# Merge phase placed in the branches' program, with y tiles stored as two fp32r parts

### Which function is being tuned?

```python
z = xn @ w_in[l]
zq, zf, zi, zo, zs, zga, zgb = jnp.split(z, IN_SPLITS, axis=-1)
y_hg = hgrn2_branch(zq, zf, zi, zo, lb_all[l], hgrn_onorm_w[l])     # 8 heads of 128
y_rw, v_first = rwkv7_branch(zs, ...)                                # 8 pairs of heads of 64
merged = (jax.nn.sigmoid(zga) * (y_hg @ w_branch_hg[l])
          + jax.nn.sigmoid(zgb) * (y_rw @ w_branch_rw[l]))
h = h + merged @ w_out[l]
hn = rmsnorm(h, norm_ffn_w[l])
h = h + hier_moe(hn, ...)                                            # 32 experts, top 2 of one group
return rmsnorm(h, final_norm_w)
```

### Which lines change?

The merge becomes part of the same block as the branches and continues the same weight ring. Its y tiles are stored by GpSimd as two parts (part 1 the high part, part 0 the rest), and loaded back as such into `y_hi` and `y_lo`, which share their place with `xn_hi` and `xn_lo`. The last pair's y tile isn't stored: VectorE splits it straight into place. In the last pair the 192 gate passes are placed earlier (39 instead of 8 behind the token transposes, 12 + 12 at levels 1 and 2 of the inversion and none at the other levels), and 48 passes of the merge, the HGRN2 halves of merged tiles 0 and 1, stand in the chunk chain and behind it. The output projection waits for four merged tiles at a time instead of all sixteen, and its four groups use two sets of PSUM banks in turn.

```diff
+def store_split(pool, io, y, row, split, count, stored):
+    pool.tensor_copy(y[:, 1, :], y[:, 0, :].bitcast(F32)).then_inc(split, 1)
+    wait_apart(pool, io["pool_waits"], split, count + 1)
+    pool.tensor_tensor(y[:, 0, :], y[:, 0, :].bitcast(F32), y[:, 1, :].bitcast(F32), ALU.subtract).then_inc(split, 1)
+    wait_apart(pool, io["pool_waits"], split, count + 2)
+    pool.dma_start(io["y_split"][bass.ds(row, 1)].rearrange("a p c t -> p (a c) t"), y[:].bitcast(F32)).then_inc(stored, 16)
...
# the last pair on ScalarE
                 split(2)
+                if last:
+                    read_out(1)
                 for lv in range(len(LEVELS)):
...
-                    if lv == 0:
+                    if lv == 0 and not last:
                         read_out(1)
-                    if lv == 1:
+                    if lv == (0 if last else 1):
                         split(3)
                     if lv == 4:
                         read_out(2)
-                        if not last:
+                        if last:
+                            merge_hi(act, keep, 0)
+                        else:
                             split(4)
...
-                if not last:
+                if last:
+                    merge_hi(act, keep, 1)
+                else:
                     split(5)
...
# the last pair on VectorE
-                    if lv == 1:
+                    if lv == (0 if last else 1):
                         split(3)
...
-                if not last:
-                    split(4)
+                split(4)
...
-                if not last:
-                    split(5)
+                split(5)
...
-                tt(y_out[:], y_mid[:], g[:], ALU.mult).then_inc(y_ready, 1)
+                tt(y_out[:, 0, :].bitcast(F32), y_mid[:], g[:], ALU.mult).then_inc(y_ready, 1)
+                if last:
+                    y_f, y_hi = y_out[:, 0, :].bitcast(F32), keep["y_hi"][:, KT - 1, :]
+                    ring_used(dve, ring, BEFORE - 1)
+                    dve.wait_ge(y_ready, PAIRS)
+                    dve.tensor_copy(y_hi, y_f).then_inc(last_hi, 1)
+                    dve.wait_ge(last_hi, 1)
+                    tt(keep["y_lo"][:, KT - 1, :], y_f, y_hi.bitcast(F32), ALU.subtract).then_inc(last_y, 1)
...
# the last pair on TensorE
+                def hg_half(count):
+                    for n in range(at_n[0] - total, min(at_n[0] - total + count, 2 * HG_HALF)):
+                        merge_half(pe, keep, n // HG_HALF, n % HG_HALF)
+                        at_n[0] += 1
...
-                dense(8)
+                dense(39 if last else 8)
...
+                at_level = (0, 12, 12, 0, 0) if last else (6,) * len(LEVELS)
...
-                    dense(6)
+                    dense(at_level[lv])
...
-                    dense(6 if lv < len(LEVELS) - 1 else 0)
+                    dense(at_level[lv] if lv < len(LEVELS) - 1 else 0)
...
+                fill = hg_half if last else dense
                 next_state(0)
-                dense(4)
+                fill(4)
...
-                        dense(3)
+                        fill(3)
...
-                dense(12)
+                fill(12)
...
-                dense(12)
+                fill(12)
...
-                dense(total)
+                fill(total)
...
+def merge_half(pe, keep, f, n):
+    ring, slot, k = keep["ring"], merge_slot(f), n // PASSES
+    if n == 0:
+        ring_ready(pe, ring, keep["ring_before"] + f)
+        pe.wait_ge(keep["mg_y_in"][0], 32)
+        pe.wait_ge(keep["z_read"][f], 1 + (keep["ring_before"] + 1 - f) // 2)
+    w = ring["lo"][slot] if n % PASSES == 2 else ring["hi"][slot]
+    y = keep["y_lo"] if n % PASSES == 1 else keep["y_hi"]
+    pe.matmul(keep["z"][f][:], w[:, k, :], y[:, k, :], start=(n == 0), stop=(n == PASSES * KT // 2 - 1), skip_group_check=True)
...
# the merge on SyncE
+            load_weights(0, merge_slot(0))
+            load_weights(1, merge_slot(1))
+            sp.wait_ge(ring["unit_done"], BEFORE + 2)
+            sp.wait_ge(keep["hg_y_stored"], 16 * HEADS)
+            rows = lambda first, last, part: io["y_split"][first:last, :, part, :].rearrange("a p t -> p a t")
+            for dst, part in ((y_hi, 1), (y_lo, 0)):
+                sp.dma_start(dst[:, 0:half, :].bitcast(F32), rows(0, half, part)).then_inc(y_in[0], 16)
+            sp.wait_ge(keep["rw_y_stored"], 16 * (HEADS - 1))
+            for dst, part in ((y_hi, 1), (y_lo, 0)):
+                sp.dma_start(dst[:, half:KT - 1, :].bitcast(F32), rows(half, KT - 1, part)).then_inc(y_in[1], 16)
+            sp.wait_ge(keep["rw_last_y"], 1)
+            sp.wait_ge(keep["rw_gate_stored"], keep["rw_gates"])
+            for f in range(2):
+                load_gates(f, f)
+            with sp.Fori(1, half) as j:
                 for q in range(2):
                     f = 2 * j + q
...
+                    load_weights(f, merge_slot(q))
+                    wait_apart(sp, ring["passed"], parts, f - 1)
+                    load_gates(f, q)
+            for n in range(4 * N_OUT):
+                load_out(n, merge_slot(n))
...
# the merge on TensorE
-            pe.wait_ge(y_lo_done, 4)
...
+            for f in range(2):
+                branch(f, f, merge_slot(f), half)
+            with pe.Fori(1, half) as j:
                 for q in range(2):
                     f = 2 * j + q
-                    ring_ready(pe, ring, f)
-                    pe.wait_ge(parts, f + 1)
...
+                    ring_ready(pe, ring, BEFORE + f)
+                    pe.wait_ge(parts, f - 1)
+                    branch(f, q, merge_slot(q), 0)
...
-            pe.wait_ge(sum_lo, KT)
...
+                    if j == 0:
+                        pe.wait_ge(sum_lo, 4 * kq + 4)
```

More of the change, by code:

```diff
@@ L99, in sb, with shared @@
         return self.ctx.enter_context(self.nc.sbuf_tensor(name, shape, dt))
[L101 to L105, removed]
+    def shared(self, *tiles):
+        views = []
+        for tile in tiles[:-1]:
+            with ExitStack() as short:
+                views.append(short.enter_context(self.nc.sbuf_tensor(*tile)))
+        return views + [self.ctx.enter_context(self.nc.sbuf_tensor(*tiles[-1]))]
     def psum(self, name, shape, dt=F32):
@@ L1074, in dense @@
                         if n == 0:
-                            ring_ready(pe, ring, BASE + m + u)
+                            ring_ready(pe, ring, unit0 + u)
                             pe.wait_ge(z_read[slot], TURN + UNITS * half + (FIRST + UNITS * q + u) // 2 + 1)
@@ L1228, in phase_merge @@
     w_out = k_tiles(io["w_out"][0])
+    BEFORE = keep["ring_before"]
     with ExitStack() as ctx:
         mem = Memory(nc, ctx)
[L1231 to L1235, removed]
+        m_hi, m_lo = (mem.sb(n, [P, KT, T], F32R) for n in ("merged_hi", "merged_lo"))
+        y_hi, y_lo, h, ring, z_in, y_in = (keep[n] for n in ("y_hi", "y_lo", "h", "ring", "z", "mg_y_in"))
         gates = [mem.sb(f"mg_gates{s}", [P, 2, T]) for s in range(2)]
[L1237 to L1245, removed]
+        part_h, part_r, merged = keep["low"]
+        out_a, out_b, z_rw = (mem.psum(n, [P, 2, T]) for n in ("mg_out_a", "mg_out_b", "mg_z_rw"))
+        z = [[z_in[s][:], z_rw[:, s, :]] for s in range(2)]
+        banks = [[out_a[:, 0, :], out_a[:, 1, :], out_b[:, 0, :], out_b[:, 1, :]], [z[0][0], z[1][0], z[0][1], z[1][1]]]
+        gates_in = sems.sem("gates_in0", "gates_in1")
+        parts, sum_ready, sum_hi, sum_lo = sems.sem("mg_parts", "sum_ready", "sum_hi", "sum_lo")
+        x_in, h_ready, group_done, branches_done, squares = sems.sem(
             "res_x_in", "h_ready", "group_done", "branches_done", "h_squares")
@@ L1248, in phase_merge, with load_weights, load_out, load_gates @@
         half = KT // 2
-        block = ctx.enter_context(nc.Block(no_gpsimd_drain=True))
+        one = lambda a, f: a[:, bass.ds(f, 1), :].rearrange("p a t -> p (a t)")
         @block.sync
         def _(sp):
[L1253 to L1256, removed]
+            def load_weights(f, slot):
+                wait_apart(sp, ring["passed"], ring["lo_done"], BEFORE + f + 1)
+                cols = bass.ds(P * f, P)
+                sp.dma_start(ring["raw"][slot][:, 0:half, :], w_hg[:, :, cols]).then_inc(ring["raw_in"][slot], 16)
+                sp.dma_start(ring["raw"][slot][:, half:KT, :], w_rw[:, :, cols]).then_inc(ring["raw_in"][slot], 16)
+            def load_out(n, slot):
+                wait_apart(sp, ring["passed"], ring["lo_done"], BEFORE + KT + n + 1)
+                for k in (0, 2):
+                    sp.dma_start(tile4(ring["raw"][slot])[:, k:k + 2, :],
+                                 w_out[:, 4 * (n % 4) + k:4 * (n % 4) + k + 2, NB * (n // 4):NB * (n // 4) + NB]
+                                 ).then_inc(ring["raw_in"][slot], 16)
+            def load_gates(f, q):
+                src = io["gate"].rearrange("(b f) p t -> f p b t", b=2)[bass.ds(f, 1)].rearrange("a p b t -> p (a b) t")
```

(111 more changed lines are left out.)

55 lines of the change are left out of this document (36 added, 19 removed).

### Where does the old version spend its time?

One profiled execution on the slowest core, in us unless ns is written; L12 is line 12 of the kernel. 1 busy time (PEld: TensorE's weight loads), 2 busy tenths in 40 slices (PEclk: granted clock), 3 DMA queues, 4 the chain that ended last, 5 costly groups with the idle time before them and its releaser, 6 DMA issues. The chain is left out here.

```text
span 2965.0 us, 39666 instructions
## 1 busy us (share of the span) xinstructions
PE 2531.0 (85%) x15609; PEld 1661.5 (56%) x15609; DVE 879.3 (30%) x1168; ACT 823.1 (28%) x1036; POOL 130.6 (4%) x212
## 2 busy tenths in 40 slices
PE   5999999999999999995999994777777877777781
PEld 4888888887777777774787874322222222222220
DVE  3333333325555555553443224000000000000004
ACT  4444444323444333442222221111111111111111
POOL 0000000000000000000000001100000000000000
PEclk9999999999999999998999996899999899999995
DMA  4333333332222322222454316799999999999984
GB/s 138 96 95 95 104 101 95 96 105 60 71 71 68 86 63 67 71 58 93 142 149 170 98 55 235 317 400 407 407 412 405 410 407 408 388 404 394 396 333 189
DMA packets 313325, 604.61 MB, mean 204 GB/s; under 512 B 19589, under 2 KB 241153, under 8 KB 258702
## 3 DMA queue, kind: packets, MB, share of 16 engines
q1 hardware_dynamic: 302160, 569.58, 52.9%
q0 software_dynamic: 11072, 33.64, 3.3%
HBM read 583.19 MB, written 37.78 MB: 209 GB/s over the span
## 5 line engine op out<-in xcount | busy, mean ns | idle before, releaser
L1805 PE MATMUL ex_gate_up<-ex_w_gate,ex_xt_sb 128*64 128x512 f32 x1024 | 481.8, 618 | 169.0 <-DMA ex_w_up<-in_expert_w_up_dram 164.1
L150 PE MATMUL in_z<-xn_hi,in_hi 128*128 128x512 f32 x1456 | 584.2, 401 | 17.7 <-DVE in_lo L182 17.7
L150 PE MATMUL in_z<-xn_lo,in_hi 128*128 128x512 f32 x1456 | 583.4, 401 | 0.0
L150 PE MATMUL in_z<-xn_hi,in_lo 128*128 128x512 f32 x1456 | 580.6, 399 | 0.0
L1807 PE MATMUL ex_gate_up<-ex_w_up,ex_xt_sb 128*64 128x512 f32 x1024 | 484.9, 621 | 0.0
L1805 PEld LDWEIGHTS ex_gate_up<-ex_w_gate,ex_xt_sb 128*64 128x64 f32 x1024 | 136.0, 141 | 484.9 <-issue 484.7
L1774 DVE TENSOR_TENSOR ex_act_g<-ex_gate_up,ex_sig 64x512 f32<-64x512 f32 x32 | 21.9, 684 | 1005.2 <-ACT ex_sig L1756 1005.2
L150 PEld LDWEIGHTS in_z<-xn_hi,in_hi 128*128 128x128 f32 x1456 | 274.5, 189 | 79.7 <-issue 21.5
L150 PEld LDWEIGHTS in_z<-xn_lo,in_hi 128*128 128x128 f32 x1456 | 274.4, 188 | 67.4 <-issue 10.8
L150 PEld LDWEIGHTS in_z<-xn_hi,in_lo 128*128 128x128 f32 x1456 | 274.2, 188 | 63.7 <-issue 5.0
L1827 PE MATMUL ex_down<-ex_w_down,ex_ht_sb 128*64 128x512 f32 x512 | 272.2, 690 | 27.7 <-ACT ex_ht_sb L1759 25.5
(11 more groups left out here) (369 smaller groups left out, 2768.4 us busy)
## 6 DMA issues: line engine op xcount, KB each, us to landing
ex_w_gate<-in_expert_w_gate_dram SPq DMA_DIRECT2D x128, 1024.0 KB, 14.8
ex_w_up<-in_expert_w_up_dram SPq DMA_DIRECT2D x128, 1024.0 KB, 28.3
ex_w_down<-in_expert_w_down_dram SPq DMA_DIRECT2D x128, 1024.0 KB, 28.2
in_raw<-in_w_in_dram SPq DMA_DIRECT2D x91, 1024.0 KB, 5.6
mg_raw<-in_w_out_dram SPq DMA_DIRECT2D x32, 512.0 KB, 4.5
mg_raw<-in_w_branch_hg_dram SPq DMA_DIRECT2D x16, 512.0 KB, 5.2
mg_raw<-in_w_branch_rw_dram SPq DMA_DIRECT2D x16, 512.0 KB, 6.2
mg_gates<-scratch_gate SPq DMA_DIRECT2D x16, 512.0 KB, 3.9
```

Of the source, the lines that this page charges most:

```text
L150: return pe.matmul(out, w[:, k, :], x[:, k, :], start=(n == 0), stop=(n == PASSES * KT - 1), skip_group_check=True)
L1805: pe.matmul(gate_up[low, :], x_t[u][:, k, :], w_gate[n][:, j, :], start=first, stop=last, skip_group_check=True)
```

### How fast was the old version?

| | |
|---|---|
| median of 3 runs | 2958.87 us |
| the profiled execution's own time | 2966.88 us |
| its span | 2965.0 us |
| mean granted TensorE clock | 0.945 |
| TensorE busy | 2531.0 us (85%) |
| VectorE busy | 879.3 us (30%) |
| ScalarE busy | 823.1 us (28%) |
| GpSimd busy | 130.6 us (4%) |
| merge passes on y (three lines), 256 each | 101.0 us for the first |

### Faster or slower?

About level: a run takes 0.26% less time than it did.

The changed kernel takes 2950.03 us (median of seven runs, 2948.16 to 2955.32), against 2958.55 us for the kernel before. An eighth run took 6701.37 us at a granted clock of 0.37 and is left out as a slow one. The ratio is 0.9974, 95% interval 0.9963 to 0.9985: faster by 8.5 us, where 22 us were forecast. The profiled execution took 2955.32 us, 5.3 us more than the median, and its span is 2953.8 us; so single times of its trace can lie some microseconds from those of a typical run.

What follows compares the result with a forecast made beforehand. TensorE was taken to set the pace where the change acts. 18 us saved ahead of the output projection and 6 at its start make 24, less 2 for GpSimd's splits and written-out loops: 2937 us, range 2925 to 2951.

Steps and rivals of the forecast that it cites:

- a stop of 31.6 us at the merge's start: Behind the last pair's chunk chain: TensorE's idle time of 31.6 us in the pair's tail and the merge's start.
- one of 3.7 us at the output projection: At the output projection's start: TensorE's idle time of 3.7 us, waiting for the last merged tile, is removed.
- the 18 us forecast ahead of the output projection: Third and fourth merge units: from an effective 1419 us, against 1412.5 to 1437.3 before, 18 us are saved.
- 48 merge passes "go into the chunk chain and the tail": Last pair's chunk chain and tail: they take in 48 merge passes, 11.1 us at 0.231 us each.
- the last y comes at about 1404 us: End of the last pair: last y at about 1404 us instead of 1386.4, its split 1.5 us later.
- late gate passes: Last pair, before the matrices: 31 gate passes moved there add 7.2 us on the path.
- a stop of 5 us that they meet: Moved gate passes: a unit's low part is ready only at 1328.35 us, stopping TensorE some 5 us.
- unfilled inversion levels: Last pair's inversion: levels 0, 3 and 4 stand without filler; no separate size given.
- The stop at the third merge unit: Third merge unit: weights issued only behind the last y and two gate loads; 5 us stop, 2.7 us clock.
- an effective 1419 us: Third merge unit's start, with 5 us of stop and 2.7 us of clock added.
- The output projection: Its start: 3.7 us of stop and 2.7 us of low clock go, 6 us saved.
- GpSimd holding VectorE: Fifteen tile stores: GpSimd's two extra operations hold VectorE 2.5 us each, 37 us, giving 2972 us; slower had 0.03.

### Why was the prediction right in direction and wrong in size?

**Main cause.** The new placement of filler in the last pair delays the recurrence, and the delay takes back most of what the shared block saves. The last y tile is 30.0 us later than before the change (1415.67 against 1385.67 us); in two other executions with the passes placed in the same way it came at 1412.6 and 1413.4 us. The first merge unit that waits for fresh weights, the third, starts behind it at 1431.5 us, 5.6 us ahead of before (1437.1), and low clock takes 2.4 of these (its first twelve passes take 5.1 us, and 2.7 at the 0.227 us of the later ones). With the gate passes put back and the merge passes moved behind the pair the last y stood at 1386.2 us, and the kernel took 2928.5 us, 21.5 us less than the changed one (2950.0) and 30.5 less than the kernel before in those runs.

**Direction: right.** The forecast said that a stop of 31.6 us at the merge's start and one of 3.7 us at the output projection would go. Both went. Faster was measured, 8.5 us (ratio 0.9974, 0.9963 to 0.9985). Of the 18 us forecast ahead of the output projection the trace shows 3.2.

**The step that failed: 48 merge passes "go into the chunk chain and the tail", and the last y comes at about 1404 us.** The forecast had the last y 17.6 us later than before, for late gate passes, a stop of 5 us that they meet (4.6 measured) and unfilled inversion levels, all ahead of the chain. For the 48 passes it added nothing: they were taken as put into free time, and the chain and the tail behind it as unchanged. In the changed kernel 18.4 us were lost ahead of the chain and 11.6 us in the chain and the tail (34.7 us in place of 23.2). That the first number comes so near to the forecast is partly luck, as it holds a stop of 3.0 us that the forecast did not have. A kernel with the early gate passes and nothing in the chain had its last y at 1403.4 us, but with such a stop too, of 2.9 us, and with an empty chain at half the clock. From the chain's entry to the last y it took 24.7 us; with the 48 passes in that place it took 32.7 to 34.7 us in three executions, 8 to 10 us of the 11.1 that the passes take by themselves. With the gate passes still early and only these 48 behind the pair, the kernel was 11 us faster (2939.0 against 2950.0).

Two things made the price. A chain round with three filler passes had already cost 1.88 us before the change against 1.53 us for one without. And in the changed kernel most of the chain ran at a granted clock of 0.50, one of the two levels (1.2 GHz), with 2.86 us a round, against 1.8 us for empty rounds at that clock. TensorE had stood still for 3.0 us ahead of the chain and, at the low clock already, for 2.0 us at its start. The Trainium skill, TensorE: Matmul & The Clock Gate, section "What's actually happening", says that a gate passes half or all of the clock pulses, by how busy the engine has been. The trace agrees with the two levels, 0.50 and 1.00; the busy time of the profile does not settle which of them is granted, as the chain had 0.50 with TensorE busy for 5.00 of 5.00 us. The forecast had no row for clock in this stretch.

**The stop at the third merge unit: right mechanism, size too small.** Its weights are requested only behind the last y. The forecast had 5 us of stop and 2.7 us of clock, with the unit at an effective 1419 us. Measured were 7.4 us and 2.4 us, and a start at 1431.5 us, an effective 1433.9. Requesting these weights ahead of the last y cut the stop to 1.6 us and the time to 2938.5 us. With the gate passes also put back and the merge passes behind the pair the same edit moved the time only from 2928.5 to 2927.9 us. So this cost hangs on the late y, and it is no cause of its own.

**The stop inside the W product was not foreseen.** In this burst of 32 small matmuls ahead of the chain TensorE did 26, then stood for 3.0 us with nothing in the profile that it waited for. With the loads of the y parts held back until that product was done, all 32 ran in one piece. The Trainium skill, Runtime: NRT & Kernel Launch, section "Instruction fetch mechanics", says that an engine's sequencer streams its code in 16 KiB blocks over a DMA queue of its own. The profile's instruction queue agrees in size, 1.33 MB in 81 packets, 16.4 KB each, and one of these packets ends inside the stop, 1.4 us before TensorE goes on. With the loads held back it had come before the burst began. That the stop is a wait for such a block, late behind 7.5 MB of y parts at a DMA share of 1.05, is the reading that fits; the profile doesn't say whose instructions a packet holds.

**The output projection: right, and needed.** Forecast: 6 us. With only its old wait put back the changed kernel took 2958.2 us, 8.2 us more, in ten runs that spread over 11.8 us. The trace shows a part of the gain given back. The changed kernel is 3.2 us ahead of before at the last merge pass and 7.1 us as the projection begins, and the projection takes 179.9 us, as long as before (179.8), though the low clock at its start is gone. Its passes stand 0.2325 us apart (a weight unit of 48 in 11.16 us) where they stood 0.2267 us apart (10.88). The steps from one group to the next got shorter, so that the fourteen units from the second to the fifteenth took 2.5 us more in all.

**GpSimd holding VectorE: the strongest rival, and rightly given a small price.** The two new operations take 0.61 and 1.28 us for each stored tile, and a weight split of VectorE that meets the second one takes 3.41 us in place of 2.29. Still the pair before the last ends within 0.8 us of before (1296.95 us) in all seven kernels of the new form, so this is nowhere on the path. In the changed kernel, timeline:

```profile
1297.90 1.28 POOL L319 TENSOR_TENSOR rw_y_out<-rw_y_out 128x512 fp32r<-128x512 f32 x1 [0.18 <-POOL rw_y_out L317]
...
1297.92 3.41 DVE L184 TENSOR_TENSOR in_lo<-in_raw,in_hi 128x2048 fp32r<-128x2048 f32 x1 [0.98 <-ACT in_hi L179]
```

The Trainium skill, GPSIMD Engine Reference, section "Specifications", lists the SBUF interfaces as shared with VectorE, with contention for VectorE instructions that have two SBUF inputs. The rows agree: the split, which has two such inputs, takes 1.12 us longer beside an operation of 1.28 us.

### What carries over to other kernels?

Filler in a latency chain is worth the idle time that it stands in, and no more; price each round with and without it from the trace, and ask what had to be moved earlier to make room. Here the 31.6 us stop could be cut to 5.7 us by keeping the old filler where it was and putting the new work behind the pair. When work is moved into a phase end, also follow the requests that hang on the moved event, here the weights of the third merge unit.

### What did the runs show of the hardware that was not expected?

- Low clock can last while TensorE looks fully busy. From 1385 to 1395 us the changed kernel had 5.00 of 5.00 us busy at 0.50, and the kernel with the loads held back had 15.00 of 15.00 at 0.50. In both the work was rounds of small matmuls with three large ones between them. The time at which the chain's clock came back differed between kernels whose chains hold the same matmuls: before 1395 us, at 1398.7, and behind 1410. What decides it stays open.
- A burst of matmuls can stop in its middle with no releaser while large loads are under way: 3.0 us here, and 1.8, 1.9 and 2.9 us in the three other kernels with the loads at that place, none with the loads held back. In all four a 16 KB packet of the instruction queue ends 1.4 to 1.5 us before TensorE goes on.
- The output projection's passes slowed from 0.2267 to 0.2325 us in every kernel of the new form, at a clock of 1.00. Operands, PSUM banks and buffers' places all differ from before; what did it was not tried and stays open.
